# Reading the last four tiles of the second gate's weights near the end of a PEER block

## The edit

The last four tiles of `gate2` leave the paired stream. They are read one by one when 62 of the 64 dot products are done, into places of down gathers that are done, and TensorE multiplies them between the last up gathers: one after up gather 56, one after 58, two after 60. The last four up gathers also go into done down places and no longer into the ring, and wait for the dot products there. VectorE sums five up gathers in place of four. ScalarE copies the second half of `gate2` in the last group and not in the fourth. All places in the ring are counted from the shorter stream.

```diff
--- before.py
+++ after.py
@@ -97,23 +97,25 @@
-LEFT = [n % RING for n in range(N_TILES - RING, N_TILES)]
+LATE = 4
+IN_PAIRS = N_TILES - LATE
+LEFT = [n % RING for n in range(IN_PAIRS - RING, IN_PAIRS)]
 HOMES = 7
 DOWN_RING, UP_RING = HOMES + 4, RING - 4
+LATE_FROM = PICKS - 2
+LATE_AFTER = {56: (0, 1), 58: (1, 2), 60: (2, 4)}
...
-BY_VECTOR = [55, 57, 59, 61]
+LAST_UPS = PER
+IN_RING = PICKS - LAST_UPS
+BY_VECTOR = [53, 55, 57, 59, 61]
@@ -230,6 +232,16 @@
+        def up_place(n):
+
+            if n < IN_RING:
+                return up_row[n % UP_RING]
+            return down_row[(PICKS - DOWN_RING + LATE + n - IN_RING) % DOWN_RING]
+
+        def late_tile(i):
+
+            return down_row[(PICKS - DOWN_RING + i) % DOWN_RING]
@@ -332,7 +353,12 @@
-                tiles(END["out_1"], N_TILES)
+                tiles(END["out_1"], IN_PAIRS)
+                sp.wait_ge(dots_done, LATE_FROM)
+                for i in range(LATE):
+                    n = IN_PAIRS + i
+                    sp.dma_start(late_tile(i)[:, :], stream[:, n // 2, n % 2 * TILE:(n % 2 + 1) * TILE])\
+                      .then_inc(late_landed[i], 16)
@@ -350,7 +376,7 @@
-                            pool.wait_ge(tile_used, N_TILES - RING + n - HOMES + 1)
+                            pool.wait_ge(tile_used, IN_PAIRS - RING + n - HOMES + 1)
@@ -361,16 +387,22 @@
+                    elif n >= IN_RING:
+                        if n % PER == 0:
+                            pool.wait_ge(ups_chosen, n // PER + 1)
+                        pool.wait_ge(dots_done, PICKS - DOWN_RING + LATE + n - IN_RING + 1)
+                        pool.indirect_dma_start(
+                            up_place(n)[:, :], None, up,
+                            bass.IndirectOffsetOnAxis(ap=up_rows[:, n:n + 1], axis=0),
+                            bounds_check=N_EXPERTS - 1, oob_is_err=False).then_inc(last_landed[n - IN_RING], 16)
...
-                        if n >= UP_RING and n - UP_RING in BY_VECTOR:
-                            pool.wait_ge(sums_done, vector_done(n - UP_RING))
-                        elif n >= UP_RING:
+                        if n >= UP_RING:
                             pool.wait_ge(ups_done, tensor_done(n - UP_RING))
@@ -383,8 +415,12 @@
-                        pe.wait_ge(pair_landed[n % RING // 2], 16 * (n // RING + 1))
-                        w = slot[n % RING].rearrange("p (c h n) -> p c h n", c=2, h=2)
+                        if n >= IN_PAIRS:
+                            pe.wait_ge(late_landed[n - IN_PAIRS], 16)
+                            w = late_tile(n - IN_PAIRS)[:, :].rearrange("p (c h n) -> p c h n", c=2, h=2)
+                        else:
+                            pe.wait_ge(pair_landed[n % RING // 2], 16 * (n // RING + 1))
+                            w = slot[n % RING].rearrange("p (c h n) -> p c h n", c=2, h=2)
@@ -642,7 +678,7 @@
-                product("gate2_1", 3, cond_lhs, opened=True)
+                product("gate2_1", 3, cond_lhs, t1=COUNT["gate2_1"] - LATE, opened=True)
@@ -662,12 +697,15 @@
...
+                    if n in LATE_AFTER:
+                        a, z = (COUNT["gate2_1"] - LATE + t for t in LATE_AFTER[n])
+                        product("gate2_1", 3, cond_lhs, t0=a, t1=z, opened=True)
@@ -796,10 +834,10 @@
-                    if k == DIAGS:
-                        for g in range(2):
-                            act.wait_ge(tile_used, END[f"gate2_{g}"])
-                            act.activation(gate[:, g, :], bank[2 + g][:, :], ACT.Copy).then_inc(gate2_ready, 1)
+                    if k == DIAGS or k == PICK_GROUPS - 1:
+                        g = int(k > DIAGS)
+                        act.wait_ge(tile_used, END[f"gate2_{g}"])
+                        act.activation(gate[:, g, :], bank[2 + g][:, :], ACT.Copy).then_inc(gate2_ready, 1)
```

More of the change, by code:

```diff
@@ L112, in tensor_done @@
     return sum(m <= n for m in BY_TENSOR)
-def vector_done(n):
-    return sum(m <= n for m in BY_VECTOR)
 FINAL = [(0, 0, BANK), (1, 0, BANK // 2), (1, BANK // 2, BANK)]
@@ L304, in build @@
         up_landed = [sem(f"up_landed{s}") for s in range(UP_RING)]
+        late_landed = [sem(f"late_landed{i}") for i in range(LATE)]
+        last_landed = [sem(f"last_landed{i}") for i in range(LAST_UPS)]
         acts_ready, sums_done = sem("acts_ready"), sem("sums_done")
@@ L310, in build, with wait_up @@
         dve_step = sem("dve_step")
+        def wait_up(engine, n):
+            if n < IN_RING:
+                engine.wait_ge(up_landed[n % UP_RING], 16 * (n // UP_RING + 1))
+            else:
+                engine.wait_ge(last_landed[n - IN_RING], 16)
         def block_of(cc):
@@ L367, in _ @@
                             pool.wait_ge(ups_chosen, n // PER + 1)
-                        if n >= UP_RING and n - UP_RING in BY_VECTOR:
-                            pool.wait_ge(sums_done, vector_done(n - UP_RING))
-                        elif n >= UP_RING:
+                        if n >= UP_RING:
                             pool.wait_ge(ups_done, tensor_done(n - UP_RING))
                         else:
-                            pool.wait_ge(tile_used, N_TILES - UP_RING + n + 1)
+                            pool.wait_ge(tile_used, IN_PAIRS - UP_RING + n + 1)
                         pool.indirect_dma_start(
@@ L656, in _ @@
                 for n in BY_TENSOR:
-                    s = n % UP_RING
                     if n == BY_TENSOR[-1]:
@@ L664, in _ @@
                         pe.wait_ge(diag_ready, n + PER)
-                    pe.wait_ge(up_landed[s], 16 * (n // UP_RING + 1))
+                    wait_up(pe, n)
                     last = n == BY_TENSOR[-1]
-                    left = weighted_sum(lhs, 0, up_row[s][:, 0:HALF], n == 0, last)
-                    right = weighted_sum(lhs, 1, up_row[s][:, HALF:D], n == 0, last)
+                    left = weighted_sum(lhs, 0, up_place(n)[:, 0:HALF], n == 0, last)
+                    right = weighted_sum(lhs, 1, up_place(n)[:, HALF:D], n == 0, last)
                     if not last:
                         right.then_inc(ups_done, 1)
+                    if n in LATE_AFTER:
+                        a, z = (COUNT["gate2_1"] - LATE + t for t in LATE_AFTER[n])
+                        product("gate2_1", 3, cond_lhs, t0=a, t1=z, opened=True)
                 left.then_inc(sum_done, 1)
@@ L1055, in _ @@
                 for i, n in enumerate(BY_VECTOR):
-                    s = n % UP_RING
                     into = vector_sum if n == BY_VECTOR[-1] else h2_rows
-                    dve.wait_ge(up_landed[s], 16 * (n // UP_RING + 1))
+                    wait_up(dve, n)
                     if i == 0:
-                        dve.tensor_scalar(into[:, :], up_row[s][:, :], acts[:, n:n + 1], None, ALU.mult)\
+                        dve.tensor_scalar(into[:, :], up_place(n)[:, :], acts[:, n:n + 1], None, ALU.mult)\
                            .then_inc(sums_done, 1)
@@ L1063, in _ @@
                         dve.wait_ge(sums_done, i)
-                        dve.scalar_tensor_tensor(out=into[:, :], in0=up_row[s][:, :], scalar=acts[:, n:n + 1],
+                        dve.scalar_tensor_tensor(out=into[:, :], in0=up_place(n)[:, :], scalar=acts[:, n:n + 1],
                                                  in1=h2_rows[:, :], op0=ALU.mult, op1=ALU.add)\
```

## The computation

```python
mod = silu(c) @ w_ada + b_ada                  # six vectors of 2048, the last one is gate2
x  = x + gate1 * (merged @ w_out)              # attention and pooling, first half of the layer
h2 = rms_norm(x, norm2_g) * (1 + scale2) + shift2
q  = (h2 @ w_query)                            # 8 heads, two halves each
s  = einsum('nhpd,hpkd->nhpk', q, sub_keys);  sv, si = top_k(s, 16)
top, pos = top_k(sv[..., 0, :, None] + sv[..., 1, None, :], 16)   # 16 experts for each head and token
idx, gate = (picked expert numbers), softmax(top)
a   = einsum('td,thkd->thk', h2, expert_down[idx])
out = einsum('thk,thkd->td', gelu(a) * gate, expert_up[idx])
x   = x + gate2 * out
```

## The kernel as it stood

| | |
|---|---|
| time, median of 3 runs | 833.32 us (830.04 to 834.38) |
| profiled execution, its own time | 833.08 us |
| its span on the slowest core | 831.3 us |
| spans of the 8 cores | 818.0 to 831.3 us |
| TensorE busy | 567.2 us (68%) |
| VectorE busy | 230.6 us (28%) |
| GpSimd busy | 127.9 us (15%) |
| bytes moved by the core's DMA | 276.23 MB, mean 332 GB/s |
| share of DMA in the chain that ended last | 77% |

### One profiled run, no edit

How to read it: one execution, slowest core, us unless ns; L and a number is a source line. 1 busy time by engine, 2 the same in 40 slices (tenths; PEclk the granted TensorE clock), 3 DMA queues, 4 the chain that set the end, 5 groups by cost and what they waited for, 6 DMA issues and landing times.

```text
span 831.3 us, 5768 instructions; the slowest of 8 cores (818.0 to 831.3 us)
## 1 busy us (share of the span) xinstructions
PE 567.2 (68%) x2328; PEld 194.1 (23%) x2328; DVE 230.6 (28%) x409; ACT 61.9 (7%) x155; POOL 127.9 (15%) x132
## 2 busy tenths in 40 slices
PE   2876686998876676676666775676754556777566
PEld 0321241443421121121111221222211112222122
DVE  1000010120000000000010000036838677799855
ACT  0200010021000000010000000101001110111100
POOL 0000000000000000000000000001425466477521
PEclk9899999999899999999899999999896779899668
DMA  8999999999999999999999999999999999999984
GB/s 271 345 341 340 343 345 341 343 342 341 339 342 344 345 346 343 348 350 345 339 344 346 348 342 347 349 346 327 347 341 335 327 336 324 335 327 292 334 313 138
DMA packets 33450, 276.23 MB, mean 332 GB/s; under 512 B 11779, under 2 KB 12035, under 8 KB 12299
## 3 DMA queue, kind: packets, MB, share of 16 engines
q1 hardware_dynamic: 14992, 207.63, 72.5%
q0 software_dynamic: 18432, 68.24, 24.5%
HBM read 341.32 MB, written 0.52 MB: 411 GB/s over the span
## 4 chain that ended last, share of the span: by engine, by line
DMA 77%; PE 14%; issue 5%; DVE 2%; POOL 1%; SPq 0%; ACT 0%; POOLq 0%; DVEq 0%
DMA slot_pair<-stream 59%; DMA slot_pair<-up,up_rows 9%; PE bank L391 8%; DMA slot_pair<-down,expert 5%; DMA home_keys<-down,expert 4%; PE bank L466 3%; PE bank L652 3%; DVE products_b L1048 1%; POOL slot_pair L374 1%; PE h_rows L641 0%; SPq L323 0%; DVE x L1073 0%; DVE gate L1072 0%; DVE dots L1048 0%; PE h_rows L583 0%
## 5 line engine op out<-in xcount | busy, mean ns | idle before, releaser
L391 PE MATMUL bank<-slot_pair,cond_rep 128*64 128x512 f32 x768 | 200.3, 668 | 109.5 <-DMA slot_pair<-stream 109.5
L652 PE MATMUL bank<-slot_pair,diag 128*64 128x512 f32 x480 | 125.8, 683 | 73.6 <-DMA slot_pair<-up,up_rows 73.6
L391 PE MATMUL bank<-slot_pair,h_t 128*64 128x512 f32 x448 | 111.8, 648 | 40.2 <-DMA slot_pair<-stream 39.0
L391 PEld LDWEIGHTS bank<-slot_pair,cond_rep 128*64 128x64 f32 x768 | 57.3, 152 | 245.8 <-issue 123.6
L360 POOL DMA_INDIRECT home_xr<-down,expert x6 | 6.1, 1012 | 574.4 <-DVE expert L1022 572.4
L652 PEld LDWEIGHTS bank<-slot_pair,diag 128*64 128x64 f32 x480 | 42.7, 157 | 155.9 <-issue 150.2
L374 POOL DMA_INDIRECT slot_pair<-up,up_rows x64 | 63.3, 989 | 87.4 <-PE bank L652 51.8
L391 PEld LDWEIGHTS bank<-slot_pair,h_t 128*64 128x64 f32 x448 | 33.5, 146 | 113.5 <-issue 69.3
L831 DVE TENSOR_TENSOR small<-h_rows,vec 128x8 f32<-128x8 f32 x8 | 1.0, 165 | 168.3 <-PE h_rows L410 168.3
L391 PE MATMUL bank<-slot_pair,m_t 128*64 128x512 f32 x128 | 34.2, 682 | 16.0 <-DMA slot_pair<-stream 15.9
L924 DVE TENSOR_TENSOR gate<-gate,bank 128x512 f32<-128x512 f32 x2 | 1.4, 688 | 96.7 <-PE bank L391 96.7
(11 more groups left out here) (179 smaller groups left out, 353.7 us busy)
## 6 DMA issues: line engine op xcount, KB each, us to landing
slot_pair<-stream SPq DMA_DIRECT2D x97, 2048.0 KB, 32.6
xr<-x_rows SPq DMA_DIRECT2D x1, 1024.0 KB, 14.2
pool_wt<-pool_w SPq DMA_DIRECT2D x1, 1024.0 KB, 34.1
keys<-keys_t SPq DMA_DIRECT2D x1, 1024.0 KB, 33.7
slot_pair<-up,up_rows POOLq DMA_INDIRECT x64, 18.9
vec<-vec_in SPq DMA_DIRECT2D x1, 488.5 KB, 4.4
slot_pair<-down,expert POOLq DMA_INDIRECT x22, 23.9
out<-x SPq DMA_DIRECT2D x1, 256.0 KB, 2.1
```

What stands on the lines that cost most here:

```text
L391: mm = pe.matmul(bank[b][h * T:(h + 1) * T, :], lhs(cc), w[:, c, h, :], start=(cc == 0 and not opened), stop=(cc == 2 * count - 1))
L652: mm = pe.matmul(bank[g][h * T:(h + 1) * T, :], lhs, rows[:, h * BANK:(h + 1) * BANK], start=first, stop=last)
```

## On the chip

Change in run time: +0.61%.

The changed kernel took 838.38 us (median of 6 runs, 837.92 to 840.02) against 834.17 us for the kernel before on the same chip. The ratio is 1.0061, with a 95% interval of 1.0047 to 1.0076, so the change made the kernel slower by about 0.6%. Ratios here are worked out from all fast runs and not from the two medians, whose quotient is 1.0050. Measured once more on another chip, where both kernels take somewhat longer, the change took 844.39 us (843.11 to 847.26) against 837.41 us, a ratio of 1.0085 (1.0063 to 1.0107).

A forecast was written before the change was run, and what follows sets the result against it. Transfers were taken to bind the kernel: gathers move forward about 11 us, last rows land at about 817.5 us instead of 820, and 6.05 us of matmuls stay. Gain 2.5 us, up to about 4.5; forecast 829.6 us, range 824 to 835 us.

The forecast's parts named there:

- The transfers bind the kernel, and all gathers move forward by about 11 us when 4.2 MB leave the stream: Weight stream and gathers: DMA busy 0.99 to 1.00; four tiles leaving are worth 12.3 us, about 11 us of it for gathers.
- 791 us: End of the dot product that releases the late reads: forecast at about 791 us instead of 802.4 us.
- The 6.05 us of matmuls behind the last landing stay: End of the kernel: the 6.05 us of matmuls, final products and stores behind the last rows were to stay unchanged.
- Some 4.4 us of DMA are free at the old end, and late tiles and gathers can fill them, so the last rows land 2.5 us earlier: From 800 to 820 us: DMA busy 0.79 and 0.77; with queues kept full, last rows land at about 817.5 us, not 820.
- The wait that the change was to take away: Last four up gathers: rows chosen earlier, but held until TensorE has read their slots, 10.45 us before the first.
- The strongest way to the other side: Kernel end: late tiles take most bandwidth, queues thin out at 231 GB/s, gathers gain only 8 us; about 3 us later, 836 us.
- A gain of 2.5 us: Whole kernel: last rows land at about 817.5 us instead of 820 and the work behind them stays, a gain of 2.5 us.
- the gain of 4.5 us named for the case that all 12.3 us carry over: Whole kernel: gain of up to about 4.5 us where the whole 12.3 us of the removed tiles carries over.

## Looking back

### Why the prediction was wrong

The prediction was 829.6 us with a range of 824 to 835 us; the kernel took 838.38 us, slower than the 834.17 us before where a small gain was expected. The main cause is the order of the work on TensorE: the products of the four late tiles, the weight tiles that are now read at the end, stand behind a late transfer, and with them TensorE works 20.3 us without a gap and ends 9.1 us behind the last landing. With the same products placed earlier 5.1 of 7.0 us of loss were gone. Up gathers are counted from 0 to 63, and core 2 is the slowest core of the changed kernel, core 1 that of the kernel before. The steps of the prediction, one by one:

**The transfers bind the kernel, and all gathers move forward by about 11 us when 4.2 MB leave the stream: right.** On core 2 the last dot product ended at 802.3 us before and at 790.8 us after, 11.5 us earlier; on the eight cores it moved by 8.3 to 15.5 us, 12.1 us in the mean. A row was misread here: the dot that ended at 802.4 us on core 1 is the 63rd, and the 62nd, which releases the late reads, ended there at 799.8 us before and at 784.6 us after, not at 791 us.

**The 6.05 us of matmuls behind the last landing stay: wrong, and this is the main cause of the loss.** TensorE works in the order of the program, and the change put four products of late tiles between up gathers 56 and 62. All four tiles had landed, the last at 810.8 us, when up gather 56 came at 811.7 us, and while they were landing TensorE had waited 7.5 and 6.2 us for up gathers 54 and 56; but the products stood behind those waits. From 811.7 us on it worked 20.3 us without a gap, 8.1 us of that on the late products, and ended at 832.1 us, 9.1 us behind the last landing at 823.0 us. Over the eight cores the end of TensorE lies 6.9 to 10.8 us behind the last landing, 8.9 us in the mean, where it was 3.3 to 5.9 us before, 4.7 us in the mean. With nothing changed but the place of the four products (one after up gather 52, two after 54, one after 56) the kernel took 839.30 us on a chip where the change took 844.39 us and the kernel before 837.41 us: 5.1 of 7.0 us are the order. Part of that is TensorE's clock, which was at the lower of its two levels when the block began: on that chip the matmuls of up gather 56 took 3.68 us in the change (granted clock 0.50) and 1.94 us in the earlier order (1.00). With the products left out altogether the ratio to the kernel before was 1.0017 (0.9999 to 1.0035), the same as with the earlier order. The prediction counted the bytes that the late tiles add at the end and did not count their matmuls, nor ask what stood in front of them.

**Some 4.4 us of DMA are free at the old end, and late tiles and gathers can fill them, so the last rows land 2.5 us earlier: wrong.** Up gather 62 landed 1.6 us earlier on core 1 (794.24 + 24.2 = 818.4 us in place of 820.0) and 2.8 us later on core 2 (795.21 + 27.2 = 822.4 us in place of 819.6); over the eight cores the last up gather landed between 1.7 us earlier and 4.2 us later, 0.9 us later in the mean. The wait that the change was to take away had been read too long: of GpSimd's 10.45 us of idle time before the first of the last four up gathers, only the last 2.9 us lie behind the choice of their rows (806.4 to 809.3 us on core 1). With the last four up gathers sent early and the tiles left in the stream, DMA was busy 0.99 from 3 to 8 us behind the last dot, where it had been 0.64, yet the time was 1.0013 of the kernel before (0.9989 to 1.0037); from the last dot to the matmuls of up gather 62 it took 17.4 us, as against 17.3 us before. The idle time only moved to the last 5 us, at a DMA share of 0.16. And reading the tiles at the end cost 13.9 us of landing (the last rows landed at 829.4 us with the four reads and at 815.5 us without them), against 14.8 us that the dots had gained in front on the same chip. So even without the block on TensorE nothing was to be won here: 1.0018 (1.0004 to 1.0033) and 1.0017 (1.0003 to 1.0030) with the earlier order.

Why the free share could not be used is argued from the trace, not isolated by a run. The DMA share is a mean over 16 engines. The packets of the changed kernel's core 2 were counted from the trace, in stretches of 2 us: how many were under way at a time, how many 8 KB rows of gathers and how many 8 KB packets of the weight queue were started, and how long one of the gathered rows took.

```
from us   under way   gathered rows   weight packets   ns of one row
  798        15.7          35               47              363
  804        16.1          28               51              410
  812        15.8          86                0              362
  814        14.0          83                0              309
  816         8.6          49                0              319
  818         4.1          24                0              309
  820         2.4          14                0              309
```

Some 16 are under way as long as there is work for all engines, and 2.4 in the last stretch, each row still taking 309 ns. This is what it looks like when a few engines have more rows left than the others: a gather skips the rows of weight zero, so its rows need not be spread evenly, and it is done when its last engine is. The Trainium skill, "DMA: Bandwidth & Descriptors", section "Why a DMA increments its semaphore by 16 and not by 1", says that a transfer runs on up to 16 engines which finish independently, and that the semaphore counts them all. The trace agrees: for the last up gather on core 2 the first of the 16 counts came at 813.4 us, the 13th at 819.6 us, and the last three at 821.4, 822.1 and 823.0 us. The spread goes with the core and not with the chip: in the five profiles of kernels that read the tiles late it was 12.1 to 14.5 us on core 6 and 5.2 to 7.5 us on core 7, and a core gathers the same number of rows in every run (8,199 on core 2). If the rows are what is uneven, the most loaded engines have no free time at the end, and each tile adds its share to them as to all others.

**The strongest way to the other side, named as the thinning of the queues and gathers that move forward too little, with 836 us: right that the late tiles take most of the bandwidth (260 of the 409 packets of 8 KB from 796 to 806 us on core 2) and that the queues then thin out (258 GB/s, then 13), wrong in the rest.** The gathers did move forward, and the block on TensorE was not among the ways that were weighed. That the loss of 3 us given for this way lies near the measured 4.2 us is luck.

**The sum does not quite come out.** A gain of 2.5 us from the 833.1 us of the profiled run gives 830.6 us. The forecast of 829.6 us lies in the middle between that and the gain of 4.5 us named for the case that all 12.3 us carry over; but 12.3 us in place of 11 us add only 1.3 us, which makes 3.8 us.

What stays open: the 0.17% by which the kernel with the earlier order is still slower than the one before (on one of the two chips the medians are equal, 839.21 us), how much of the order's 5.1 us is the clock, and the uneven load of the engines, for which no kernel was made.

### What to carry to other kernels

When work is moved to the end of a kernel, place it on the in-order engine by when its data land, in front of the waits that it can fill; put behind a late transfer, work whose data are long there becomes a block that starts only when that transfer lands. A DMA share of 0.8 need not be a free fifth, as here, where the engines end at different times: send the late transfers alone, without the rest of the change, and see whether the last landing moves. Bytes moved from a full stretch to the end bring in front about what they cost behind (14.8 and 13.9 us here), unless the end waits for something else.

### What was not expected of the hardware

The late tiles, loaded by SyncE beside GpSimd's gathers, took about two thirds of the bytes while both queues had work: on core 2 from 796 to 806 us, 260 packets of 8 KB against 149. By turns the two queues were level. A row that a gather skips leaves a packet of 4 bytes in place of one of 8 KB, about half of the gathered rows on this core (8,185 of 16,384), and with all packets counted 293 of the tiles were started against 296 of the gathers. The Trainium skill, "DMA: Bandwidth & Descriptors", section "Queues, rings and completion order", says that each engine takes turns between the queues that have work, a packet at a time. The trace agrees, with 293 against 296 (303 against 313 on core 1), so a skipped row takes a turn like any other and brings no bytes. Up gather 56, issued at 779.12 us, needed 32.48 us to land; with the four reads left out its matmuls started 19.2 us behind its issue.

TensorE's clock was at its lower level, 1.2 GHz, when the block began: 0.50 was granted from 800 to 810 us, a stretch in which it was busy 3.68 of 10 us, and up gather 56 took 3.68 us; from 820 to 830 us, with TensorE busy all the time, 1.00 was granted (2.4 GHz). The first two pieces of the block, 3.68 and 2.93 us in the chain against 1.72 us later, cost 3.2 us more than at the higher level.
